# The opening of a two-block fp32 kernel: load order, one split moved to VectorE, and the order of terms in the first product

## The chip, the cores and the metric

One core of a Trainium2 chip runs the whole program. The metric is the device time of one execution in microseconds, the median of a few executions of the same kernel. The engines are named as in the profile: PE is TensorE (PEld its weight loads), DVE VectorE, ACT ScalarE, POOL GpSimd and SP SyncE. A name with a q (SPq, ACTq) is that engine's sequencer issuing a DMA.

## The reference

Two transformer blocks over 256 tokens of width 1024, in fp32. The first block has two layers. Each layer takes six modulation rows from `silu(c) @ ada_w[layer] + ada_b[layer]`, applies a modulated RMS norm, a mixer (retention in layer 0, a gated spatial mixer in layer 1), a second modulated norm and a feed-forward part that picks 16 experts per head and token from 16384. The second block has a hybrid attention and convolution mixer, a cross attention and an MLP. What matters here is only the beginning:

```python
c_act = jax.nn.silu(c)
mod = c_act @ ada_w[layer] + ada_b[layer]
sh1, sc1, g1, sh2, sc2, g2 = jnp.split(mod, 6, axis=-1)
h = modulate(rmsnorm(x, norm_mix[layer]), sh1, sc1)   # h * (1 + sc1) + sh1
...
proj = h @ w_in                                       # retention, 12 chunks of 512 columns
q = rotary(q.reshape(B, S, H, Dk), positions)
```

## The kernel before

**Split products.** Weights arrive in blocks of 512 rows by 512 columns (1 MB). Each block is split into a high part (`ring_high`, written by ACT in `highs`, L2117) and a low part (`ring_low`, the block minus its high part, written over the block itself, by DVE in `lows`, L1293). The tokens are split in the same way into `hT_high` and `hT_low`. A product is the sum of three terms: high weights by high tokens, high weights by low tokens, low weights by high tokens. The ring has four places for blocks (`ring`, R = 4) and four for high parts. PE frees a block with `w_used` or with the end of its sum (`sum_ready`), and SP then loads the next block into the place.

**The opening.** SP issues the loads in one queue: the small table `col` (L513), eight pieces `first` of 1 MB with the first two modulation rows' weights (L515), among them after the second piece the tokens `x` (1 MB, L517) and the identity `ident` (L518), and then four ring blocks (L530). Behind these it waits for `first_used` and goes on with the other modulation rows' weights, `ada` and `mod` (L485).

DVE runs `first_modulations`: each of the pieces is multiplied by its entry of `col` and added to the one before (L1450, L1454, the last piece in two halves L1462). Between the fourth and the fifth piece it waits for the root of the tokens' mean square, which ACT makes of `x` (L2130, L2522), and writes its reciprocal `rstd` (L1459). With that ACT scales the tokens (L2528, `r_h`), PE turns them (`turn_rows`, L791), and ACT takes the turned tiles (L2206, `r_xT`). PE then runs four matmuls on constants (`keep_running`, L775), whose output nothing reads, and waits for the last piece. It sums the rows over the partitions with 16 matmuls of one column (`sum_first_columns`, L767; the profile lists each in two passes, so 32). DVE makes of them `first_cols`, the scale and the shift of each feature (L1468, L1471). ACT writes `hT_high` (L2536) and DVE the full value `r_full` and its low part `hT_low` (L1475, L1303), feature tile by feature tile, eight times.

**The first product.** `first_columns_product` (L746) computes chunk 0 of `ret_in` from blocks 0 and 1. For each block it runs the three terms one after the other, 16 matmuls of 256 columns each. The low part of block 0 is made by POOL (`low_by_pool`, L577), which waits for ACT's high part of that block. The low parts of all other blocks are DVE's. Block 1's stands behind the eighth feature tile, blocks 2 and 3 follow, and then the rotary tables from the positions `r_pos` (L1485 and on), which ACT's queue loads at L2525, before ACT scales the tokens. After that DVE rotates chunk 0 (L1515 to L1521) and makes the low part of block 4, and so on. From chunk 1 on PE runs `columns_product` (L721).

POOL's program starts with the low part of block 0. Behind it stand the loads of the first gain and bias rows (`load_gain_and_bias`: L612, 4 KB, and L607, a row of `norm_mix` spread over 128 partitions, 512 KB). They wait for nothing but the zeroing of the bias row (`bias_zero`, L2092 on DVE). The order on each engine is that of the code: no scheduler moves anything.

Of the kernel before, what the change touches and what calls it, by code (L numbers as in the profile page):

```python
# [17 lines left out]
P = 128  # L18
# [167 lines left out]
def two_blocks(nc, w, out):  # L186
# [42 lines left out]
    low_by_pool = [0]  # L229
    low_by_dve = [i for i in range(limit) if i not in low_by_pool]  # L230
# [3 lines left out]
    with ExitStack() as ctx:  # L234
# [3 lines left out]
        def sem(name):  # L238
            return ctx.enter_context(nc.semaphore(name))
# [109 lines left out]
        w_high, w_low, w_low_pool = sem("w_high"), sem("w_low"), sem("w_low_pool")  # L349
# [161 lines left out]
        @block.sync  # L511
        def _(sp):
            sp.dma_start(col[:], w["cols"]).then_inc(c_in, 16)  # L513
            for k in range(KD):
                sp.dma_start(first_rows[k].rearrange("p a d -> p (a d)"), w["ada_w"][0, k * P:(k + 1) * P, 0:2 * D]).then_inc(first_in[k], 16)  # L515
                if k == 1:
                    sp.dma_start(x[:], w["x"][0].rearrange("(t p) d -> p t d", p=P)).then_inc(x_in, 16)  # L517
                    sp.dma_start(ident[:], w["ident"]).then_inc(cst_in, 16)  # L518
            for i in range(limit):
                if raw_before[i] is not None:  # L520
                    wait_block_free(sp, raw_before[i])
                if i in early:
                    l = query_first.index(i - 4 - early[i] + R)
                    if early[i] == R:
                        sp.wait_ge(sum_ready, SUM[("sgu_out", 1) if l else ("ret_out", 1)] + 1)
                    else:
                        sp.wait_ge(h_ready, h_count(1 + 2 * l, 1, 1))
                if i in behind_rows:
                    sp.wait_ge(dot_ready, behind_rows[i])
                sp.dma_start(raws[raw_at[i]], blocks[i]).then_inc(w_in[raw_at[i]], 16)  # L530
                for j in loaded_after[i]:
                    if j == 6 * KD:
                        sp.wait_ge(x_ready, norm_count(2, 1))
                    load_ada(sp, j)
            for t in range(TT):
                sp.wait_ge(out_ready, t + 1)
                sp.dma_start(out[0, t * P:(t + 1) * P, :], f_out[:, t, :]).then_inc(out_done, 16)
            sp.wait_ge(out_done, 16 * TT)
# [3 lines left out]
        def _(pool):  # L542
# [30 lines left out]
            def lows(blocks_here):  # L573

                for i in blocks_here:
                    pool.wait_ge(w_high, i + 1)
                    nc.gpsimd.tensor_tensor(raw_lows[raw_at[i]], raws[raw_at[i]], ring_high[:, high_at[i]].bitcast(F32), ALU.subtract)\  # L577
                        .then_inc(w_low_pool, 1)

# [38 lines left out]
            lows(low_by_pool[0:1])  # L618
# [25 lines left out]
        def _(pe):  # L644
# [9 lines left out]
            def split(i):  # L654

                if i in low_by_pool:
                    pe.wait_ge(w_low_pool, low_by_pool.index(i) + 1)
                else:
                    pe.wait_ge(w_low, low_by_dve.index(i) + 1)
                return ring_high[:, high_at[i]], raw_lows[raw_at[i]]  # L660
# [66 lines left out]
            def first_columns_product():  # L727
# [4 lines left out]
                for kb in range(2):  # L732
                    i = first_block_of[name] + kb
                    high, low = ring_high[:, high_at[i]], raw_lows[raw_at[i]]
                    for term, (a, b) in enumerate(((high, hT[0]), (high, hT[1]), (low, hT[0]))):
                        if term == 0:
                            pe.wait_ge(w_high, i + 1)
                        elif term == 2:
                            split(i)
                        for k in range(BK):  # L740
                            kk = kb * BK + k
                            if term < 2:
                                pe.wait_ge((t_high, first_low)[term], kk + 1)
                            for nt in range(4):
                                n_tile = slice(nt * P, (nt + 1) * P)
                                mm = nc.tensor.matmul(acc[:, nt // 2, nt % 2 * S:(nt % 2 + 1) * S], a[:, k, n_tile], b[:, kk, :],  # L746
                                                      start=(kk == 0 and nt % 2 == 0 and term == 0), stop=(kk == KD - 1 and term == 2),
                                                      skip_group_check=True)
                    mm.then_inc(sum_ready if kb else w_used, 1)
# [530 lines left out]
        def _(dve):  # L1280
# [6 lines left out]
            def lows(upto):  # L1287

                while split_blocks[0] <= upto:
                    i = split_blocks[0]  # L1290
                    if i not in low_by_pool:
                        dve.wait_ge(w_high, i + 1)
                        did(V.tensor_tensor(raw_lows[raw_at[i]], raws[raw_at[i]], ring_high[:, high_at[i]].bitcast(F32), ALU.subtract),  # L1293
                            w_low, low_by_dve.index(i) + 1)
# [147 lines left out]
            def first_modulations():  # L1442
# [3 lines left out]
                for k in range(KD):  # L1446
# [9 lines left out]
                    if k == 3:  # L1456
# [17 lines left out]
                for k in range(KD):  # L1474
# [3 lines left out]
                    if k % BK == BK - 1:  # L1478
                        lows(k // BK)
# [624 lines left out]
        def _(act):  # L2104
# [420 lines left out]
            act.dma_start(r_pos, bc(w["positions"], [P, S])).then_inc(rope_in, 16)  # L2525
# [6 lines left out]
            highs(0)  # L2532
            act.wait_ge(first_cols_ready, 1)
# [78 lines left out]
```

## Time and profile before

| | us |
|---|---|
| median of 3 runs | 2240.28 |
| lowest and highest | 2239.32, 2241.86 |
| profiled execution, its own time | 2242.59 |
| span of the profile, first to last instruction | 2240.8 |

| engine | busy us | share of the span |
|---|---|---|
| PE | 1973.3 | 88% |
| DVE | 1561.9 | 70% |
| ACT | 1029.4 | 46% |
| POOL | 623.7 | 28% |

The profiled execution's time is 1.8 us longer than its span and 2.31 us longer than the median. The profile names the instructions of one execution with their start, counted from the first instruction. An idle time stands in brackets with what ended it.

### The profile page before, as it was taken

The page shows a single profiled execution, that of the slowest core. Times are in us where ns is not written, and L with a number is a line of the kernel's source. Part 1 is how long each engine was busy: PE and PEld are TensorE (multiplying, and loading weights), DVE is VectorE, ACT ScalarE, POOL GpSimd, SP SyncE. Part 2 cuts the span into 40 slices and gives each one's busy share as a digit, 9 for nine tenths or more (in the row PEclk, how much of TensorE's full clock was granted, in tenths as well). Part 3 has the DMA queues.
Part 4 walks back from the last instruction along what each step waited for, and adds up shares of the span by engine and source line. Part 5 has one row for each costly group of instructions (what it writes and reads, how often), then busy time and mean ns, then how long its engine had stood idle before and what let it go on. Part 6 is the DMA issues. An engine that isn't in the chain of part 4 may idle for free. (4 is left out here: it accounts for less than half of the span.)

```text
span 2240.8 us, 24068 instructions
## 1 busy us (share of the span) xinstructions
PE 1973.3 (88%) x8100; PEld 1242.8 (55%) x8100; DVE 1561.9 (70%) x2944; ACT 1029.4 (46%) x2171; POOL 623.7 (28%) x552
## 2 busy tenths in 40 slices
PE   6999899977778888899999998888888889999998
PEld 5886755422223233479876544334343326888987
DVE  7977787767667775578878767676777655565654
ACT  4344355544444444344444644444455444544443
POOL 1000154534434444100005444444445430200000
PEclk9999999999998999999999999999989999999999
DMA  8895799999999999886669999999999995333553
GB/s 333 302 330 204 283 421 421 421 422 421 421 421 421 422 421 421 326 320 230 231 256 417 418 421 420 421 421 421 421 408 421 422 421 199 127 141 132 188 188 132
DMA packets 112396, 761.24 MB, mean 340 GB/s; under 512 B 12832, under 2 KB 13600, under 8 KB 26128
## 3 DMA queue, kind: packets, MB, share of 16 engines
q0 software_dynamic: 76480, 548.94, 59.1%
q1 hardware_dynamic: 34832, 207.74, 25.2%
q10 hardware_dynamic: 960, 3.01, 0.4%
q8 instruction: 64, 1.05, 0.2%
q14 instruction: 60, 0.49, 0.1%
HBM read 758.60 MB, written 1.05 MB: 339 GB/s over the span
## 5 line engine op out<-in xcount | busy, mean ns | idle before, releaser
L1025 PE MATMUL pair<-uv,p_diag 128*128 128x512 f32 x1352 | 648.5, 614 | 114.1 <-ACT p_diag L2325 112.1
L1705 DVE CUSTOM_DVE_ANT_0 uv<-uv,p_h 128x1024 f32<-128x1024 f32 x338 | 413.5, 1224 | 241.0 <-DMA uv<-in_peer_uv,p_idx 239.9
L569 POOL DMA_INDIRECT uv<-in_peer_uv,p_idx x338 | 396.8, 1174 | 506.8 <-PE pair L1025 372.9
L1025 PEld LDWEIGHTS pair<-uv,p_diag 128*128 128x128 f32 x1352 | 241.7, 192 | 492.8 <-ACT p_diag L2325 276.0
L1293 DVE TENSOR_TENSOR ring_low<-ring,ring_high 128x2048 fp32r<-128x2048 f32 x143 | 326.7, 2298 | 118.3 <-ACT ring_high L2117 116.9
L2317 ACT ACTIVATE p_act<-p_dot 128x1 f32<-128x1 f32 x512 | 103.5, 202 | 627.1 <-DVE p_dot L1705 625.0
L2117 ACT ACTIVATE ring_high<-ring 128x2048 fp32r<-128x2048 f32 x144 | 272.1, 1908 | 185.3 <-DMA ring<-in_ret_w_in 47.7
L721 PE MATMUL pair<-hT_high,ring_high 128*128 128x256 f32 x960 | 287.7, 300 | 2.3 <-DVE ring_low L1293 2.3
L1025 PE MATMUL pair<-uv_high,p_diag 128*128 128x512 f32 x464 | 233.0, 634 | 53.1 <-ACT p_diag L2325 49.5
L721 PE MATMUL pair<-hT_low,ring_high 128*128 128x256 f32 x960 | 272.3, 284 | 0.0
L721 PE MATMUL pair<-hT_high,ring_low 128*128 128x256 f32 x896 | 254.2, 284 | 0.0
L2325 ACT ACTIVATE p_diag<-ident,p_w 128x128 f32<-128x128 f32 x512 | 205.7, 402 | 17.6 <-PE pair L1025 0.6
L1705 DVE CUSTOM_DVE_ANT_0 uv_high<-uv_high,p_h 128x1024 f32<-128x1024 f32 x116 | 142.1, 1225 | 86.2 <-DMA uv_high<-in_peer_uv,p_idx 85.9
L721 PEld LDWEIGHTS pair<-hT_high,ring_high 128*128 128x128 f32 x960 | 184.8, 193 | 14.0 <-issue 12.2
L1025 PEld LDWEIGHTS pair<-uv_high,p_diag 128*128 128x128 f32 x464 | 86.4, 199 | 187.2 <-ACT p_diag L2325 103.7
L721 PEld LDWEIGHTS pair<-hT_low,ring_high 128*128 128x128 f32 x960 | 184.8, 192 | 8.3 <-issue 8.2
L569 POOL DMA_INDIRECT uv_high<-in_peer_uv,p_idx x116 | 129.7, 1118 | 198.7 <-PE pair L1025 171.7
L2321 ACT ACTIVATE p_w<-p_act,p_gate 128x1 f32<-128x1 f32 x512 | 150.7, 294 | 50.1 <-ACT p_act L2317 1.9
L721 PEld LDWEIGHTS pair<-hT_high,ring_low 128*128 128x128 f32 x896 | 172.4, 192 | 0.0
L1025 PE MATMUL pair<-spare,p_diag 128*128 128x512 f32 x232 | 122.5, 654 | 32.2 <-ACT p_diag L2325 32.2
L1705 DVE CUSTOM_DVE_ANT_0 spare<-spare,p_h 128x1024 f32<-128x1024 f32 x58 | 71.0, 1224 | 50.1 <-DMA spare<-in_peer_uv,p_idx 49.9
L673 PE MATMUL pair<-ring_high,hT_high 128*128 128x512 f32 x240 | 97.0, 404 | 5.2 <-DVE ring_low L1293 3.6
(409 smaller groups left out, 2664.7 us busy)
## 6 DMA issues: line engine op xcount, KB each, us to landing
ada<-in_ada_w SPq DMA_DIRECT2D x50, 512.0 KB, 5.9
ring<-in_ret_w_in SPq DMA_DIRECT2D x24, 1024.0 KB, 6.0
ring<-in_sgu_w_in SPq DMA_DIRECT2D x24, 1024.0 KB, 7.6
ring<-in_w_up SPq DMA_DIRECT2D x16, 1024.0 KB, 4.7
ring<-in_w_down SPq DMA_DIRECT2D x16, 1024.0 KB, 4.8
mod<-in_ada_w SPq DMA_DIRECT2D x30, 512.0 KB, 6.0
ring<-in_peer_w_query SPq DMA_DIRECT2D x12, 1024.0 KB, 7.4
ring<-in_sgu_w_out SPq DMA_DIRECT2D x12, 1024.0 KB, 5.1
```

What stands on the lines that cost most here:

```text
L569: nc.gpsimd.indirect_dma_start(uv_rows[SLOT[l][s]].rearrange("p a d -> p (a d)"), None, experts, bass.IndirectOffsetOnAxis(ap=p_idx[:, k:k ...
L673: mm = nc.tensor.matmul(acc[:, t, :], a, b[:, k, :], start=(first and k == 0 and j == 0), stop=(last and k == BK - 1 and j == 2))
L721: mm = nc.tensor.matmul(acc[:, nt // 2, nt % 2 * S:(nt % 2 + 1) * S], a[:, k, n_tile], b[:, kk, :], start=(kk == 0 and nt % 2 == 0 and j = ...
L1025: mm = nc.tensor.matmul(acc[:, half, :], p_diag[:, n % DIAGS, :], v[:, half * 512:(half + 1) * 512], start=(k == 0), stop=(k == PICKS - 1))
L1293: did(V.tensor_tensor(raw_lows[raw_at[i]], raws[raw_at[i]], ring_high[:, high_at[i]].bitcast(F32), ALU.subtract), w_low, low_by_dve.index( ...
L1705: V.tensor_tensor_reduce(out=u, in0=u, in1=p_h[:, s // PICKS, :], scale=1.0, scalar=0.0, op0=ALU.mult, op1=ALU.add, accum_out=p_dot[:, n % ...
L2117: did(A.activation(ring_high[:, high_at[i]], raws[raw_at[i]], ACT.Copy), w_high, i + 1)
L2317: did(A.activation(p_act[:, d:d + 1], p_dot[:, d:d + 1], ACT.Gelu_apprx_tanh))
L2321: did(A.activation(p_w[:, d:d + 1], p_act[:, d:d + 1], ACT.Copy, scale=p_gate[:, s % PICKS:s % PICKS + 1]))
L2325: did(A.activation(p_diag[:, n % DIAGS, :], ident[:], ACT.Copy, scale=p_w[:, d:d + 1]), diag_ready, n + 1)
```

## The change

Six edits, all of which act before the first chunk of `ret_in` is done:

- SP issues `x` ahead of all eight `first` pieces, and `ident` after the first of them.
- DVE writes `rstd` after the second piece, not after the fourth.
- ACT's queue loads the positions after the high part of block 0, not before the scaling of the tokens.
- POOL makes no low part. DVE makes those of blocks 0 and 1, both after the eighth feature tile.
- `first_columns_product` runs the terms in the order high-high and high-low of block 0, high-high and high-low of block 1, then low-high of block 0 and of block 1.
- The semaphore `w_low_pool` is gone, and `w_low` counts every block.

```diff
@@ SP
             sp.dma_start(col[:], w["cols"]).then_inc(c_in, 16)
+            sp.dma_start(x[:], w["x"][0].rearrange("(t p) d -> p t d", p=P)).then_inc(x_in, 16)
             for k in range(KD):
                 sp.dma_start(first_rows[k].rearrange("p a d -> p (a d)"), w["ada_w"][0, k * P:(k + 1) * P, 0:2 * D]).then_inc(first_in[k], 16)
-                if k == 1:
-                    sp.dma_start(x[:], w["x"][0].rearrange("(t p) d -> p t d", p=P)).then_inc(x_in, 16)
+                if k == 0:
                     sp.dma_start(ident[:], w["ident"]).then_inc(cst_in, 16)
@@ POOL
-            lows(low_by_pool[0:1])
             pool.wait_ge(bias_zero, 1)
             modulation_rows(range(2, 8))
@@ PE, first_columns_product
-                for kb in range(2):
+                for kb, term in ((0, 0), (0, 1), (1, 0), (1, 1), (0, 2), (1, 2)):
                     i = first_block_of[name] + kb
...
-                    mm.then_inc(sum_ready if kb else w_used, 1)
+                    if term == 2:
+                        mm.then_inc(sum_ready if kb else w_used, 1)
@@ DVE, first_modulations
-                    if k == 3:
+                    if k == 1:
                         dve.sem_inc(x_ready, TT)
                         dve.wait_ge(root_ready, norm_count(0, 1))
                         did(V.reciprocal(rstd[:], root[:]), rstd_ready, 1)
...
                     low_of(hT_low[:, k, :], hT_high[:, k, :], r_full[:, k, :], signal=(first_low, k + 1))
-                    if k % BK == BK - 1:
-                        lows(k // BK)
+                lows(1)
@@ ACT
-            act.dma_start(r_pos, bc(w["positions"], [P, S])).then_inc(rope_in, 16)
             act.wait_ge(rstd_ready, 1)
...
             highs(0)
+            act.dma_start(r_pos, bc(w["positions"], [P, S])).then_inc(rope_in, 16)
             act.wait_ge(first_cols_ready, 1)
```

The order on the engines where the steps of the prediction lie follows. The number behind `first` is that of its buffer: 52 is the first piece, 59 the last.

SP's queue from its first load on, before:

```order
L513 DMA col<-in_cols 128x89
L515 DMA first_52<-in_ada_w 128x2048
L515 DMA first_53<-in_ada_w 128x2048
L517 DMA x<-in_x 128x2x1024
L518 DMA ident<-in_ident 128x128
L515 DMA first_54<-in_ada_w 128x2048
```

and with the change:

```order
L511 DMA col<-in_cols 128x89
L512 DMA x<-in_x 128x2x1024
L514 DMA first_52<-in_ada_w 128x2048
L516 DMA ident<-in_ident 128x128
L514 DMA first_53<-in_ada_w 128x2048
L514 DMA first_54<-in_ada_w 128x2048
```

`x` moved ahead of two pieces. The third piece and everything behind it have the same loads ahead of them as before.

DVE's pieces around the reciprocal, before:

```order
L1450 TENSOR_SCALAR first_52<-first_52,col 128x2048
L1454 SCALAR_TENSOR_TENSOR first_53<-first_53,col,first_52 128x2048
L1454 SCALAR_TENSOR_TENSOR first_54<-first_54,col,first_53 128x2048
L1454 SCALAR_TENSOR_TENSOR first_55<-first_55,col,first_54 128x2048
L1459 RECIPROCAL rstd<-root 128x2
L1454 SCALAR_TENSOR_TENSOR first_56<-first_56,col,first_55 128x2048
```

and with the change:

```order
L1436 TENSOR_SCALAR first_52<-first_52,col 128x2048
L1440 SCALAR_TENSOR_TENSOR first_53<-first_53,col,first_52 128x2048
L1445 RECIPROCAL rstd<-root 128x2
L1440 SCALAR_TENSOR_TENSOR first_54<-first_54,col,first_53 128x2048
L1440 SCALAR_TENSOR_TENSOR first_55<-first_55,col,first_54 128x2048
```

The reciprocal, for which ACT's scaling and then PE's turning wait, stands two pieces earlier.

PE's program from its start into the first product, before:

```order
L791 MATMUL small<-ident,r_h 128x128 x16
L775 MATMUL small<-ones,ident 128x512 x4
L767 MATMUL small<-ones,first_59 128x1 x16
L746 MATMUL pair<-hT_high,ring_high 128x256 x16
L746 MATMUL pair<-hT_low,ring_high 128x256 x16
L746 MATMUL pair<-hT_high,ring_low 128x256 x16
L746 MATMUL pair<-hT_high,ring_high 128x256 x16
```

and with the change:

```order
L779 MATMUL small<-ident,r_h 128x128 x16
L763 MATMUL small<-ones,ident 128x512 x4
L755 MATMUL small<-ones,first_59 128x1 x16
L733 MATMUL pair<-hT_high,ring_high 128x256 x16
L733 MATMUL pair<-hT_low,ring_high 128x256 x16
L733 MATMUL pair<-hT_high,ring_high 128x256 x16
L733 MATMUL pair<-hT_low,ring_high 128x256 x16
L733 MATMUL pair<-hT_high,ring_low 128x256 x32
```

The two terms with low weights moved to the end of the product. The constant matmuls (128x512) stay right behind the turning, ahead of the sums that wait for the last piece.

## Rows read from the trace of the kernel before

**Rows 1.** Timeline of DVE, opening; start, length, instruction, idle before it and what ended it.

```profile
8.74 2.35 DVE L1454 SCALAR_TENSOR_TENSOR first<-first,col,first 128x2048 f32<-128x2048 f32 x1 [1.23 <-DMA first<-in_ada_w]
...
18.78 0.16 DVE L1459 RECIPROCAL rstd<-root 128x2 f32<-128x2 f32 x1
...
22.51 4.83 DVE L1454 SCALAR_TENSOR_TENSOR first<-first,col,first 128x2048 f32<-128x2048 f32 x2 [1.14 <-DMA first<-in_ada_w]
27.49 2.48 DVE L1462 SCALAR_TENSOR_TENSOR first<-first,col,first 128x1024 f32<-128x1024 f32 x2
...
33.68 2.97 DVE L1475 TENSOR_SCALAR r_full<-r_xT,first_cols 128x256 f32<-128x256 f32 x1
...
37.02 0.41 DVE L1475 TENSOR_SCALAR r_full<-r_xT,first_cols 128x256 f32<-128x256 f32 x1
...
37.87 0.41 DVE L1475 TENSOR_SCALAR r_full<-r_xT,first_cols 128x256 f32<-128x256 f32 x1
...
42.92 6.69 DVE L1293 TENSOR_TENSOR ring_low<-ring,ring_high 128x2048 fp32r<-128x2048 f32 x3
```

**Rows 2.** Timeline of PE, from its first matmul to the third chunk.

```profile
19.84 1.94 PE L791 MATMUL small<-ident,r_h 128*128 128x128 f32 x8 [19.84 <-ACT r_h L2528]
...
23.93 4.09 PE L775 MATMUL small<-ones,ident 128*128 128x512 f32 x8
28.83 4.51 PE L767 MATMUL small<-ones,first 128*128 128x1 f32 x32 [0.81 <-DVE first L1462]
34.37 3.75 PE L746 MATMUL pair<-hT_high,ring_high 128*128 128x256 f32 x16 [1.03 <-ACT hT_high L2536]
37.92 2.51 PE L746 MATMUL pair<-hT_low,ring_high 128*128 128x256 f32 x16
40.27 2.08 PE L746 MATMUL pair<-hT_high,ring_low 128*128 128x256 f32 x16
...
60.64 0.39 PE L721 MATMUL pair<-hT_high,ring_high 128*128 128x256 f32 x1 [1.02 <-DVE ring_low L1293]
```

**Rows 3.** Timeline of POOL, its first work on data.

```profile
31.96 4.54 POOL L577 TENSOR_TENSOR ring_low<-ring,ring_high 128x2048 fp32r<-128x2048 f32 x1 [31.53 <-ACT ring_high L2117]
```

**Rows 4.** DMA queues between 17.5 and 21.5 us; packets, MB, share of 16 engines.

```profile
q1 hardware_dynamic: 155, 1.14, 78.2%
q10 hardware_dynamic: 138, 0.13, 9.7%
```

**Rows 5.** DMA queues between 22 and 30 us.

```profile
q1 hardware_dynamic: 468, 3.41, 100.8%
```

**Rows 6.** DMA queues between 37.8 and 41.6 us.

```profile
q1 hardware_dynamic: 308, 1.07, 71.0%
q0 software_dynamic: 149, 0.48, 31.8%
```

**Rows 7.** Stretches of time for PE; length, PE busy (instructions), granted clock, DMA share, GB/s.

```profile
31.50:32.00 0.50, 0.50 (x5) 0.57 1.10 459
...
240.00:243.00 3.00, 0.10 (x1) 1.00 0.95 360
243.00:243.50 0.50, 0.00 (x0) 0.70 1.43 426
```

**Rows 8.** Timeline of PE between 28 and 30.6 us and between 31.92 and 33.4 us.

```profile
28.83 1.95 PE L767 MATMUL small<-ones,first 128*128 128x1 f32 x16 [0.81 <-DVE first L1462]
...
31.92 1.42 PE L767 MATMUL small<-ones,first 128*128 128x1 f32 x6
```

**Rows 9.** Timeline of ACT, the high parts of the tokens.

```profile
33.62 2.07 ACT L2536 ACTIVATE hT_high<-r_xT,first_cols 128x256 fp32r<-128x256 f32 x4 [1.74 <-DVEq L1473]
...
37.40 2.06 ACT L2536 ACTIVATE hT_high<-r_xT,first_cols 128x256 fp32r<-128x256 f32 x4
```

**Rows 10.** Line L767: matmul durations in ns (min/median/max).

```profile
L767 PE MATMUL small<-ones,first x32: 250/250/353, 28.8 to 33.0; 128*128 128x1 f32 x32
```

**Rows 11.** Timeline of SP, loads of ring blocks 4 to 6.

```profile
42.37 11.85 SPq L530 DMA_DIRECT2D ring<-in_ret_w_in  x3
```

More of the change, by code:

```diff
@@ L228, in two_blocks @@
     high_before = [max((j for j in range(i) if high_at[j] == high_at[i]), default=None) for i in range(limit)]
-    low_by_pool = [0]
-    low_by_dve = [i for i in range(limit) if i not in low_by_pool]
     SLOT, SLOT_BEFORE = pick_slots()
@@ L348, in two_blocks @@
         w_in = [sem(f"w_in{i}") for i in range(R + 2)]
-        w_high, w_low, w_low_pool = sem("w_high"), sem("w_low"), sem("w_low_pool")
+        w_high, w_low = sem("w_high"), sem("w_low")
         t_high = sem("t_high")
@@ L571, in gathers @@
                         .then_inc(landed[l, s][0], 16)
[L573 to L578, printed above, removed]
             def convolution():
@@ L654, in split @@
             def split(i):
[L656 to L659, printed above, removed]
+                pe.wait_ge(w_low, i + 1)
                 return ring_high[:, high_at[i]], raw_lows[raw_at[i]]
@@ L731, in first_columns_product @@
                 acc = sum_of(name)
-                for kb in range(2):
+                for kb, term in ((0, 0), (0, 1), (1, 0), (1, 1), (0, 2), (1, 2)):
                     i = first_block_of[name] + kb
                     high, low = ring_high[:, high_at[i]], raw_lows[raw_at[i]]
[L735 to L748, printed above, removed]
-                    mm.then_inc(sum_ready if kb else w_used, 1)
+                    a, b = ((high, hT[0]), (high, hT[1]), (low, hT[0]))[term]
+                    if term == 0:
+                        pe.wait_ge(w_high, i + 1)
+                    elif term == 2:
+                        split(i)
+                    for k in range(BK):
+                        kk = kb * BK + k
+                        if term < 2:
+                            pe.wait_ge((t_high, first_low)[term], kk + 1)
+                        for nt in range(4):
+                            n_tile = slice(nt * P, (nt + 1) * P)
+                            mm = nc.tensor.matmul(acc[:, nt // 2, nt % 2 * S:(nt % 2 + 1) * S], a[:, k, n_tile], b[:, kk, :],
+                                                  start=(kk == 0 and nt % 2 == 0 and term == 0), stop=(kk == KD - 1 and term == 2),
+                                                  skip_group_check=True)
+                    if term == 2:
+                        mm.then_inc(sum_ready if kb else w_used, 1)
             def sum_mod(v):
@@ L1290, in lows @@
                     i = split_blocks[0]
[L1291 to L1294, printed above, removed]
+                    dve.wait_ge(w_high, i + 1)
+                    did(V.tensor_tensor(raw_lows[raw_at[i]], raws[raw_at[i]], ring_high[:, high_at[i]].bitcast(F32), ALU.subtract), w_low, i + 1)
                     split_blocks[0] += 1
```

## The prediction

> **What bounds the kernel now.** I read the timelines of DVE and PE over the first 62 us, then the DMA queues by stretch, then the granted clock, and last who waited for whom up to 200 us. All edits lie in the opening, so the question is what sets the start of the third chunk of `ret_in`, at 60.64 us [rows 2]. From there on PE stands still only once up to the end of retention's chunks, so what the opening gains or loses is carried on unchanged.
>
> The reader is to see a chain in four links. First, DMA: DVE waits for the pieces of the first modulation rows (1.14 us at 22.51), its steps of 2.35 us fit between their landings, and the last piece is taken up at 27.49, just as it lands [rows 1]. The queue moves 3.41 MB in 8 us, 426 GB/s, so a piece of 1.05 MB takes 2.46 us [rows 5]. Second, the 32 one-column passes on PE, from 28.83 to 33.34 [rows 2]. Third, DVE from 33.68 without a gap: eight feature tiles until 42.92, three low parts (6.69), the rotary tables, chunk 0's rotation and block 4's low part, for which PE stands 1.02 us at 60.64 [rows 1, 2]. Fourth, in that chain the first tile's operation takes 2.97 us where the later ones take 0.41, because POOL's low part runs from 31.96 to 36.50 and DVE gets on when it ends [rows 1, 3].
>
> **The change part by part.**
>
> *Tokens first.* The last piece has the same loads of SP ahead of it as before. The second piece lands one piece later. It was taken up at 8.74 [rows 1], so now at 11.2 plus the 1.4 of the next paragraphs, 12.6; it is done at 15.0, and the reciprocal follows there instead of at 18.78. DVE loses nothing, since for the third piece it still waits for DMA. The end of PE's constant matmuls, 23.93 + 4.09 = 28.02, lay 9.2 us behind the reciprocal [rows 1, 2] and so goes to about 24.2. On the path this gives nothing, because the sums wait for the last piece.
>
> *Positions later.* The load of 128 KB runs in ACT's queue, q10. While it did, q1 moved 1.14 MB in 4 us, where 426 GB/s would have given 1.70: 0.56 MB or 1.3 us for 0.13 MB [rows 4, 5]. It now runs behind the last piece: **-1.3 us**. DVE wants the positions at 49.5, some 17 us after the new issue, so that wait stays hidden. Ring blocks 2 and 3 may come 1.3 us later; ACT takes them after 39.4 [rows 9], and they landed before that.
>
> *POOL's queue.* What this edit moves besides the low part are the two loads behind it, bias row and `norm_mix`, 0.53 MB in all. They now go out at about 3 us, into the stream of the pieces. When they ran before, q1 moved 1.07 MB in 3.8 us instead of 1.62, 1.3 us lost for 0.48 MB, so 1.4 us for the whole [rows 5, 6]: **+1.4 us** on the last piece. It would be nothing only if they fell into the first 3 us, when the queues have not filled; bounds 0 and +1.4, and I take the upper one, as POOL waits for DVE to zero the bias row before it issues them. SP's and POOL's later loads keep their order.
>
> *Low parts on DVE.* Without POOL the first tile takes 0.41, a saving of 2.56. But a tile every 0.85 us [rows 1] now outruns ACT. The fifth low part could start at 33.68 + 4 x 0.85 + 0.5 = 37.6, and ACT's fifth high part, which stands behind block 1's, starts at 37.40 and takes some 0.6 [rows 9]: 0.4 to 0.5 are lost. The eight tiles take 6.8 + 0.5 = 7.3 us, and the low parts start at 41.0 instead of 42.92, 1.9 earlier. There are four of them now instead of three, each 6.69 / 3 = 2.2: **+0.3 us** for everything behind.
>
> *Terms.* PE's first term takes 3.55 (34.37 to 37.92), a term at full clock 1.9 [rows 2]. Three more terms bring it to about 43.7. Block 0's low part is ready at 43.2 and block 1's at 45.4, when PE wants it at 45.6. PE is done at 47.5 instead of 47.9, which only makes its wait at 60.64 longer, since DVE ends that one. Cost nothing; without the cover it would be 0.1 or 0.2. The price of the new order is that block 0's place comes free after the fifth term, at 45.6 and not at 42.37 [rows 11], so block 4 is loaded 3.2 us later. DVE ends its low part just before 60.64, so starts it near 58.3, and ACT needs some 2 ahead of it: there are 10 us for a load whose queue is empty.
>
> *The clock.* This is the term that decides. PE has dense work until 28.02 now, stands 0.8 us, runs the one-column passes, and in their midst, shortly after 31.5, the granted clock falls from 2.4 to 1.2 GHz. In another place PE stands from 240.1 to beyond 243.5, and the clock falls within that gap, in its last half microsecond [rows 7]. With the change dense work ends at about 24.2 and the sums start at about 28.9: a gap of 4.7 us with nothing in it, longer than that second one, so the clock should have fallen before the sums start. At full clock 16 passes take 1.95, less the length of the last (0.25) a pass every 0.113; at half clock 6 take 1.42, less 0.35, one every 0.214 [rows 8, 10]. All 32 at half clock: 31 x 0.214 + 0.35 = 7.0 instead of 4.51: **+2.5 us**. Bounds: 0, if the fall comes behind them, and +2.5. I take +2.5, since the gap of 4.7 is longer than the one in which the rows show a fall.
>
> The Trainium skill speaks against this term: in "TensorE: Matmul & The Clock Gate", section "LDWEIGHTS (loading the stationary operand)", a weight load takes its columns divided by 1.2, in ns, with no word of the clock. By that the 32 loads of 128 columns would cost an estimated 3.4 us at either clock, this term would vanish, and the sum would be +0.4. The measured spacing of 0.214 us at half clock does not agree with it, so the sum goes by the row.
>
> *Sum.* -1.3 + 1.4 + 2.5 + 0.3 = +2.9 us. Against the profiled execution's own 2242.59 that is 2245.5. The median of the runs lies 2.31 lower, at 2240.28, so **2243.2**.
>
> **The rivals.** What this kernel's measurement can tell from no change is about 0.2%, 4.5 us.
>
> *A. The clock holds.* The sums keep full clock for all or much of their time. For it: in the opening the clock held from 28.02 to 31.5 with only one-column passes, and a fall 3.5 us behind 24.2 leaves little before 28.9; if dense work ends a microsecond later than I reckon, part of the sums keeps full clock. Against it: PE is wholly idle in this gap. The sum is -1.3 + 1.4 + 0.3 = +0.4, 2240.7. If POOL's loads are also hidden, -1.0, 2239.3. That would count as no change too.
>
> *B. Early loads are free, the clock falls.* -1.3 + 0 + 2.5 + 0.3 = +1.5, 2241.8.
>
> *C. Slower by more than 0.2%: a cold first product.* If the clock stays at half beyond the first term, each further pass of the first product costs 0.214 instead of 0.12. PE has 1.0 us of slack [rows 2] and 0.4 more from this change; behind that every pass is on the path. It decides from about 32 passes on: 32 x 0.094 = 3.0, less 1.4, plus 2.9 gives 4.5. For the five terms, 80 passes: 7.5 - 1.4 + 2.9 = +9.0, 2249.3. For it: PE has been without dense work for longer. Against it: in the rows the second term is already mostly at full speed (2.51 for 16) after one term of dense work, and the passes are as dense as before.
>
> *D. Faster by more than 0.2%.* The change would have to return the whole stall of 2.56, the 1.3 of the positions and more; the fourth low part takes the first away. The profile has no other wait before 60.64 that it could free.
>
> *E. The change does nothing where it is measured*, because a wait further on absorbs the shift: PE stands from 240.1 to beyond 243.5 for a ring block [rows 7]. That wait is fed by SP, DVE and PE, which all come later by the same amount, so it shifts and does not shrink. Result within 0.5 of 2240.3.
>
> **How the numbers follow.** The forecast (+2.9) has 0.5, A 0.2, B 0.13, E 0.06, C 0.07, D 0.04. All but C and D lie within 0.2%: 0.89. The predicted time is the likeliest case's, 2243.2. The range runs from A's lower end, 2239.3, less 1.0 for the spread of the medians (2239.3 to 2241.9), to the forecast plus 1.6 for a cold stretch that reaches beyond the first term, plus 1.0: 2238.3 to 2245.8.
>
> **What would show it.** In the changed kernel's profile: the last piece is taken up within 0.3 us of 27.5 (DMA terms cancel); the load of `norm_mix` is issued near 3 us; the constant matmuls end near 24; the granted clock is half before 28.9, and the sums take 7 us instead of 4.5; the first `r_full` takes 0.4; the fifth low part waits for ACT; four low parts end about 0.3 later than three did, apart from the shift; PE starts the third chunk near 63.5. The forecast is wrong if the sums run at full clock, if the last piece lands more than 1 us off, or if PE waits inside the first product.

## The result and the profile after

| | before | changed |
|---|---|---|
| median, us (15 runs each, same chip) | 2240.31 | 2244.59 |
| lowest and highest | 2238.58, 2244.22 | 2243.21, 2247.25 |
| profiled execution, its own time | 2242.59 | 2243.57 |
| span of its profile | 2240.8 | 2241.8 |

The ratio of the medians is 1.0019, with an interval of 1.0012 to 1.0025: 2.7 to 5.6 us slower, 4.28 by the medians. The interval leaves out 1, so the change is a small loss and not nothing. It is within the 0.2% that the prediction calls no change, near its upper edge. The predicted 2243.2 was 1.4 us too low, and the range 2238.3 to 2245.8 holds the result. Against the runs that it started from (2240.28) the forecast was +2.9 us.

VectorE's timeline of the changed kernel (start, length, instruction, idle time before it and what ended it):

```profile
13.54 2.35 DVE L1440 SCALAR_TENSOR_TENSOR first<-first,col,first 128x2048 f32<-128x2048 f32 x1 [2.36 <-DMA first<-in_ada_w]
15.81 0.16 DVE L1445 RECIPROCAL rstd<-root 128x2 f32<-128x2 f32 x1
...
28.45 2.48 DVE L1448 SCALAR_TENSOR_TENSOR first<-first,col,first 128x1024 f32<-128x1024 f32 x2
...
37.11 0.41 DVE L1461 TENSOR_SCALAR r_full<-r_xT,first_cols 128x256 f32<-128x256 f32 x1
...
41.55 0.43 DVE L1289 TENSOR_TENSOR hT_low<-r_full,hT_high 128x256 fp32r<-128x256 f32 x1 [0.53 <-ACT hT_high L2521]
...
44.42 8.89 DVE L1280 TENSOR_TENSOR ring_low<-ring,ring_high 128x2048 fp32r<-128x2048 f32 x4
```

The last piece is taken up 0.96 us later than before (27.49, [rows 1]). The first `r_full` takes 0.41 and no longer 2.97. The fifth low part waits 0.53 for ScalarE, and there are four low parts of blocks in a row where there were three.

TensorE's timeline:

```profile
20.96 4.12 PE L763 MATMUL small<-ones,ident 128*128 128x512 f32 x8
29.79 6.99 PE L755 MATMUL small<-ones,first 128*128 128x1 f32 x32 [4.71 <-DVE first L1448]
37.80 3.75 PE L733 MATMUL pair<-hT_high,ring_high 128*128 128x256 f32 x16 [1.02 <-ACT hT_high L2521]
41.35 2.50 PE L733 MATMUL pair<-hT_low,ring_high 128*128 128x256 f32 x16
...
47.53 4.00 PE L733 MATMUL pair<-hT_high,ring_low 128*128 128x256 f32 x32
...
51.37 0.28 PE L708 MATMUL pair<-hT_high,ring_high 128*128 128x256 f32 x1
...
64.41 0.39 PE L708 MATMUL pair<-hT_high,ring_high 128*128 128x256 f32 x1 [1.36 <-DVE ring_low L1280]
```

The constant matmuls end at 25.08, then TensorE stands for 4.71 us, and the one-column sums take 6.99 us where they took 4.51 [rows 2]. The first product runs without a wait, its two low-weight terms together at the end, and the second chunk follows it at 51.37. Before, the second chunk started here:

```profile
47.94 0.28 PE L721 MATMUL pair<-hT_high,ring_high 128*128 128x256 f32 x1
```

The third chunk starts at 64.41 instead of 60.64: **+3.77 us**.

Stretches of time (length, busy time of PE, PEld, DVE, ACT and POOL, granted clock, DMA share, GB/s):

```profile
28.00:28.50 0.50, 0.00 (x0) 0.00 (x0) 0.37 (x2) 0.00 (x0) 0.00 (x0) 1.00 0.86 360
28.50:29.00 0.50, 0.00 (x0) 0.00 (x0) 0.50 (x1) 0.00 (x0) 0.00 (x0) 0.66 1.14 475
29.00:30.00 1.00, 0.21 (x1) 0.21 (x2) 1.00 (x2) 0.00 (x0) 0.00 (x0) 0.50 0.99 410
```

The granted clock falls from 2.4 to 1.2 GHz while TensorE is idle, some 0.8 to 1.3 us before the sums start at 29.79. All 32 passes run at half clock. Before, it fell in their midst, after 31.5 [rows 7].

POOL's load of `norm_mix`, with the change and before:

```profile
3.02 0.56 POOL L598 DMA_DIRECT2D gain<-in_norm_mix  x1
```

```profile
37.12 0.56 POOL L607 DMA_DIRECT2D gain<-in_norm_mix  x1
```

The DMA queues between 6.3 and 10 us (packets, MB, share of 16 engines), with the change and before:

```profile
q1 hardware_dynamic: 194, 0.77, 50.9%
q0 software_dynamic: 160, 0.50, 45.2%
```

```profile
q1 hardware_dynamic: 305, 1.52, 99.4%
```

POOL issues `norm_mix` at 3.02 and no longer at 37.12. Beside this load SP's queue q1 moves 0.77 MB in 3.7 us, where 426 GB/s would be 1.58. Between 17.5 and 21.5 us, where the positions had left it 1.14 MB [rows 4], q1 now has the DMA engines to itself:

```profile
q1 hardware_dynamic: 231, 1.70, 100.9%
```

**Where the 3.77 us come from.** The last piece +0.96. The sums 6.99 - 4.51 = +2.48. VectorE from its first `r_full` to the end of the low parts: 44.42 + 8.89 - 37.11 = 16.20, before 42.92 + 6.69 - 33.68 = 15.93, so +0.27. Together 3.71. The start of the first tile follows the sums' end by 0.33 or 0.34 us in both.

**What becomes of them.** SP's last load of `ret_in` goes out at 156.58 us, before at 152.81, still +3.77. A wait further on does not swallow the shift. In these two executions the difference then changes: the first `early_scores` load goes out at 260.65 against 258.37, and the ends lie only 1.0 apart. The medians differ by 4.28, so the later changes belong to single executions. The kernel before alone spreads over 7.5 us in 33 runs (2237.63 to 2245.12).

### The profile page after: what moved, and what is told of

The parts are those of the page before. It is cut to its first block and busy times, and to the rows that moved or that the text cites. A ratio compares the mean times of both kernels' runs of the same rounds, so it can differ in the third digit from the quotient of the medians.

```text
span 2241.8 us, 24068 instructions
## 1 busy us (share of the span) xinstructions
PE 1976.3 (88%) x8100; PEld 1245.3 (56%) x8100; DVE 1561.3 (70%) x2945; ACT 1029.4 (46%) x2171; POOL 625.4 (28%) x551
## 5 line engine op out<-in xcount | busy, mean ns | idle before, releaser
L1013 PE MATMUL pair<-spare,p_diag 128*128 128x512 f32 x232 | 121.7, 650 | 31.3 <-ACT p_diag L2310 29.5
```

Of the source, the lines that this page charges most:

```text
L1013: mm = nc.tensor.matmul(acc[:, half, :], p_diag[:, n % DIAGS, :], v[:, half * 512:(half + 1) * 512], start=(k == 0), stop=(k == PICKS - 1))
```

## The experiments

The twelve versions were timed in groups of four, each group against runs of the kernel before beside it. The table has the readings of each profiled execution (us), then the medians' difference from the kernel before and the ratio. "Last load" is the shift of SP's last load of `ret_in` against 152.81. That is the measure of what the opening costs.

| run | last piece | sums | third chunk | last load | median, difference | ratio [interval] |
|---|---|---|---|---|---|---|
| before | 27.49 | 4.51 | 60.64 | 0 | | |
| changed | 28.45 | 6.99 | 64.41 | +3.77 | +4.28 | 1.0019 [1.0012, 1.0025] |
| e9_after | 28.24 | 6.98 | 64.20 | +3.56 | +5.07 | 1.0022 [1.0013, 1.0031] |
| e1_fill | 28.20 | 5.09 | 62.27 | +1.63 | +2.46 | 1.0011 [1.0002, 1.0020] |
| e2_hold | 26.58 | 6.99 | 62.55 | +1.91 | +1.56 | 1.0006 [0.9997, 1.0015] |
| e3_both | 26.34 | 4.47 | 59.79 | -0.84 | +1.89 | 1.0007 [0.9998, 1.0016] |
| e10_both | 26.40 | 3.63 | 59.26 | -1.38 | +2.80 | 1.0008 [0.9999, 1.0017] |
| e8_high | 26.41 | 4.65 | 59.60 | -1.03 | +2.27 | 1.0008 [0.9999, 1.0017] |
| e4_tokens | 28.19 | 6.99 | no wait there | +2.35 | +2.38 | 1.0009 [1.0000, 1.0018] |
| e5_pos | 26.42 | 3.63 | 59.57 | -1.08 | -0.88 | 0.9996 [0.9987, 1.0005] |
| e11_pos | 26.27 | 3.63 | 59.44 | -1.20 | +0.21 | 0.9997 [0.9988, 1.0006] |
| e6_loads | 28.69 | 3.73 | 61.86 | +1.22 | +2.21 | 1.0011 [1.0002, 1.0020] |
| e7_terms | 28.19 | 6.99 | no wait there | +5.07 | +6.39 | 1.0031 [1.0019, 1.0042] |
| e12_lows | 26.41 | 3.63 | 59.87 | -0.78 | +0.10 | 0.9999 [0.9990, 1.0008] |

An interval reaches some 1.5 us to either side in the row of the changed kernel and 2.0 or more in the others. So a difference of 1 us between two rows is read from the traces alone.

### e9_after: the changed kernel once more

> The changed kernel once more, for a second execution in the profile and times in the same call as the next three. Theory (what the opening loses is carried to the end): third chunk's first matmul at 64.4 us, median 3.8 to 4.3 above the kernel before. Rival (the median moves by as much between calls as the variants differ): the median is less than 2 or more than 6 above it.

The opening repeats to 0.2 us (64.20). The median was 5.07 above the kernel before, where up to 4.3 was expected: 0.8 outside the theory's bounds and well inside the interval. The rival's bounds (under 2, over 6) it did not reach. TensorE's sums, and a stretch of time around their start:

```profile
29.58 6.98 PE L755 MATMUL small<-ones,first 128*128 128x1 f32 x32 [4.16 <-DVE first L1448]
```

```profile
29.50:30.00 0.50, 0.42 (x2) 0.42 (x3) 0.50 (x2) 0.00 (x0) 0.00 (x0) 0.58 0.88 361
```

The granted clock is 1.00 up to 29.5 and 0.58 in the half microsecond behind, so it fell near 29.6, just as the sums began. In the first execution it fell some 1.1 us ahead of them. The whole term was paid in both, but here with nothing to spare.

### e1_fill: dense work in the gap

Nine constant matmuls in place of four; the profile lists each in two passes. (The expectations of e8_high and e10_both say ten, and mean these nine.)

```diff
-            keep_running(("first_mod", 0), 4)
+            keep_running(("first_mod", 0), 9)
```

> The changed kernel with nine constant matmuls instead of four ahead of the one-column sums, so that TensorE has dense work until about 29.4 instead of 25.1 us. Theory (the clock: the gap ahead of the sums costs 2.5 of the 3.8 us by which the third chunk starts later): the granted clock is full at the sums, they take 4.5 instead of 7.0 us, the third chunk starts near 61.9 instead of 64.4, and the median falls by 2.5 us to about 2242.1. Rival (the sums' length is covered by something else, or the time is lost elsewhere): the sums get short, but the third chunk moves by less than 1 us and the median stays at 2244.6.

TensorE's timeline:

```profile
20.75 8.30 PE L763 MATMUL small<-ones,ident 128*128 128x512 f32 x18
29.54 5.09 PE L755 MATMUL small<-ones,first 128*128 128x1 f32 x32 [0.49 <-DVE first L1448]
```

The sums take 1.90 us less. The granted clock falls between 31.5 and 32.0 (0.65 there), in their midst as before the change. The third chunk comes 2.14 us earlier than in the changed kernel; of this 0.25 is the last piece (28.20), which came at 28.24 in e9_after without any edit. The median stands 2.46 above the kernel before and no longer 4.28, a fall of 1.8 where 2.5 was expected. This is the test of the clock term, and it holds: without the gap the term is gone but for 0.6 us.

### e2_hold: POOL's first loads out of the stream

```diff
+            pool.wait_ge(w_high, 1)
             pool.wait_ge(bias_zero, 1)
             modulation_rows(range(2, 8))
```

> The changed kernel in which GpSimd's first loads (bias row and norm_mix) again wait for the high part of block 0. Theory (these loads sit in the stream of the first pieces and cost 1.9 us there, against 1.3 us gained by the positions): the last piece is taken up at about 26.5 instead of 28.45, the third chunk starts near 62.5 with the sums still at half clock (7 us), and the median falls by 1.9 us to about 2242.7. Rival (the loads' place costs nothing, the pieces come later because the tokens are ahead of them): the last piece stays at 28.4 and the median at 2244.6.

```profile
14.15 12.29 DVE L1441 SCALAR_TENSOR_TENSOR first<-first,col,first 128x2048 f32<-128x2048 f32 x5
26.58 2.48 DVE L1449 SCALAR_TENSOR_TENSOR first<-first,col,first 128x1024 f32<-128x1024 f32 x2
```

The last piece comes 1.87 us earlier, and the third chunk 1.86. The sums stay at 6.99. So the two terms, early loads and clock, are separate.

### e3_both and e10_both: both edits, twice

> Both: nine constant matmuls and the first loads held until the high part of block 0. Theory: the terms add up. Third chunk at 64.4 - 2.5 - 1.9 = 60.0, 0.6 earlier than in the kernel before; median near 2239.7, no change against before. Rival (they overlap): third chunk later than 61, median above 2241.5.

TensorE in e3_both:

```profile
18.85 8.66 PE L764 MATMUL small<-ones,ident 128*128 128x512 f32 x18
27.68 4.47 PE L756 MATMUL small<-ones,first 128*128 128x1 f32 x32 [0.18 <-DVE first L1449]
...
59.79 0.39 PE L709 MATMUL pair<-hT_high,ring_high 128*128 128x256 f32 x1 [1.48 <-DVE ring_low L1281]
```

The opening did what was expected: 59.79 us, 4.62 less than the changed kernel and 0.85 less than the kernel before. The median did not: 2242.54, only 2.05 below the changed kernel and 1.89 above the kernel before. So it was run again.

> The changed kernel with ten constant matmuls and POOL's first loads held, once more: its opening was 4.6 us shorter than the changed kernel's, its median only 2.0 below. Theory (chance of the executions): opening at 59.8 us again, and the median now 0.9 below the kernel before, 4.7 below the changed kernel in this call. Rival (a part of the gain is lost in a later stage, in every execution): median again 1 to 3 above the kernel before, and the SP loads of this execution show it between the same two stages as in the first.

The opening was 59.26, and the median 2.80 above the kernel before: the first theory, chance, failed. The second execution's loads do not settle the place. In the shifts of SP's loads against the one profiled execution of the kernel before, e3_both loses 1.5 us between 1062 and 1069 us and 1.3 between 1192 and 1562, and e10_both 1.6 and 1.5. But the first of these steps is also in the profiled executions of the changed kernel, e5_pos and e11_pos (1.4 each), and the second, of about 1.4, in those of the changed kernel and e5_pos. And ahead of the first step, between 1055 and 1062, each of these runs gains 1.4 to 2.2, which points to the one execution with which all are compared. Between 1037 and 1048 e10_both loses 1.2 and e8_high 1.3, and e3_both nothing. Part of the opening's gain is missing at the end in e3_both, e10_both and e8_high, by 2.7 to 4.2 us. Where it goes stays open.

### e8_high: block 1's split behind the feature tiles

```diff
-                if k == BK - 1:
+                if k == KD - 1:
                     highs(1)
```

> The changed kernel with ten constant matmuls instead of five in the gap and POOL's first loads held until ring block 0's high part (both as in the run that had both), and ACT's split of ring block 1 (highs(1)) behind all eight feature tiles instead of behind four. Theory: the fifth low part of the features no longer waits 0.5 us for ACT, so VectorE reaches its split of block 0 0.5 us earlier, and the third chunk starts at 59.3 instead of 59.8 us; the median is 0.5 us below the run that had both (2242.0 by its median of 2242.5, which isn't to be told apart; the trace decides). Rival: block 1's high part comes 3 us later and TensorE or VectorE waits for it instead, third chunk at 59.8 or later.

VectorE waits for ScalarE at the first tile only (0.23). From its first `r_full` to the third chunk it takes 59.60 - 32.73 = 26.87 us. In the changed kernel that is 64.41 - 37.11 = 27.30, in e10_both 59.26 - 31.96 = 27.30. The 0.43 is the fifth low part's wait (0.52 in e10_both) less the 0.09 that lies ahead of each of the other low parts. The sums were 0.18 longer than in e3_both, which hides half of the gain in the third chunk's start. Nobody waited for block 1's high part instead.

### e5_pos and e11_pos: the positions alone

```diff
-            act.dma_start(r_pos, bc(w["positions"], [P, S])).then_inc(rope_in, 16)
             act.wait_ge(rstd_ready, 1)
...
             highs(0)
+            act.dma_start(r_pos, bc(w["positions"], [P, S])).then_inc(rope_in, 16)
```

> The kernel before, with one part of the change alone: ACT issues the load of the positions (r_pos) behind the first split of the ring (highs(0)) instead of ahead of the normalised tokens. Theory (the positions cost SP's stream of first pieces the bytes that the queue lost in 17.5 to 21.5 us, 1.3 us): last piece used at 26.2 us instead of 27.5, first one-column sums at 27.5 instead of 28.8, third chunk's first matmul at 59.3 instead of 60.6 us, median 1.3 us below the kernel before. Rival (the pieces are bound by VectorE's chain or by the size of the stream, not by this transfer): last piece at 27.5 and third chunk at 60.6, median unchanged. Rival (positions late for the rotary tables): VectorE waits near 38 to 42 us and the third chunk starts after 61.

> The kernel before with the positions behind the first split, once more. Theory (opening 1.07 us shorter, carried to the end): third chunk at 59.6 us, median 1.1 below the kernel before. Rival (no gain at the end): median within 0.3 of it.

In e5_pos VectorE, then TensorE:

```profile
26.42 2.48 DVE L1462 SCALAR_TENSOR_TENSOR first<-first,col,first 128x1024 f32<-128x1024 f32 x2
...
32.14 3.44 DVE L1475 TENSOR_SCALAR r_full<-r_xT,first_cols 128x256 f32<-128x256 f32 x1
```

```profile
23.91 4.42 PE L775 MATMUL small<-ones,ident 128*128 128x512 f32 x8
28.17 3.63 PE L767 MATMUL small<-ones,first 128*128 128x1 f32 x32
...
59.57 0.39 PE L721 MATMUL pair<-hT_high,ring_high 128*128 128x256 f32 x1 [1.02 <-DVE ring_low L1293]
```

The last piece comes 1.07 us earlier and not 1.3, and the third chunk moves by the same 1.07. In e11_pos the figures are 1.22 and 1.20. The rotary tables do not wait. The sums end at 31.80, 1.5 earlier than before, yet only 1.07 arrives: VectorE's first tile now stands 3.44 us instead of 2.97, since it gets on when POOL's low part ends. With POOL's low part in place the third chunk starts 30.7 us after block 0 lands, whatever the sums do within limits: 59.57 - 28.89 here, 60.64 - 29.97 before, 61.86 - 31.16 in e6_loads. At the end of the kernel the gain is not to be told from nothing: -0.88 and +0.21.

### e6_loads: the early loads alone

`norm_mix` and the first bias row go out ahead of POOL's low part, everything else is as before the change.

```diff
-            lows(low_by_pool[0:1])
             pool.wait_ge(bias_zero, 1)
-            modulation_rows(range(2, 8))
+            modulation_rows(range(2, 3))
+            pool.dma_start(mod_gain, bc(gain_rows.pop(3), [P, D])).then_inc(mod_gain_in, 16)
+            lows(low_by_pool[0:1])
+            modulation_rows(range(3, 8))
```

> The kernel before, with POOL's first bias row and the gain row norm_mix (0.5 MB each) loaded ahead of its low part instead of behind it; nothing else moves. Theory (a POOL load of 0.5 MB in 3 to 10 us takes 0.8 MB from SP's queue, 1.9 us of its stream): last piece used at 29.4 us instead of 27.5, third chunk's first matmul at 62.5 instead of 60.6, median 1.9 above the kernel before. The prediction's own figure for this term was 1.4 us: last piece 28.9, third chunk 62.0. Rival (what was lost early is given back, since the stream ends at the same total of bytes): last piece at 27.5 to 28.0, median unchanged; then the last piece's lateness in the changed kernel comes from another part of it.

The last piece was taken up at 28.69, +1.20. The expected 1.9 missed, and the prediction's 1.4 was nearer. VectorE's third piece, in e6_loads and before:

```profile
15.70 4.83 DVE L1459 SCALAR_TENSOR_TENSOR first<-first,col,first 128x2048 f32<-128x2048 f32 x2 [3.98 <-DMA first<-in_ada_w]
```

```profile
14.02 4.84 DVE L1454 SCALAR_TENSOR_TENSOR first<-first,col,first 128x2048 f32<-128x2048 f32 x2 [2.92 <-DMA first<-in_ada_w]
```

There the delay is 1.68, and 0.5 of it is gone by the last piece. The DMA queues of e6_loads between 17.5 and 21.5 us show where:

```profile
q1 hardware_dynamic: 209, 1.52, 93.1%
q10 hardware_dynamic: 100, 0.10, 9.2%
```

Beside 0.10 MB of positions q1 moved 1.52 MB, where the kernel before shows 1.14 beside 0.13 [rows 4]. Up to 24 us, when the last 0.03 MB of positions are through, q1 is 0.29 MB short of 426 GB/s here (0.7 us), and 0.56 MB before (1.3 us). The positions were cheaper by 0.6. The same two loads cost 1.20 us in this order of transfers and 1.87 in the changed kernel's (changed against e2_hold). The rival "given back" was wrong in the main: about 0.5 came back, block 0 landed 1.19 us later and the third chunk started 1.22 later.

### e4_tokens: tokens and reciprocal alone

The kernel before, with `x` ahead of all pieces and the reciprocal behind the second, as in the change's first two edits.

> The kernel before with two edits of the six alone: tokens ahead of the first piece and the reciprocal after the second piece. Theory: the last piece is taken up at 27.5 as before, but the constant matmuls end near 23, the clock is at half when the sums start, they take 7.0 us, and the third chunk starts near 63.1; median +2.5 us, about 2242.8. Rival (loading the tokens earlier gains, or costs, by itself): third chunk within 1 us of 60.6 and median within 1 us of 2240.3.

VectorE and POOL in e4_tokens:

```profile
18.34 9.71 DVE L1454 SCALAR_TENSOR_TENSOR first<-first,col,first 128x2048 f32<-128x2048 f32 x4 [1.65 <-DMA first<-in_ada_w]
28.19 2.48 DVE L1462 SCALAR_TENSOR_TENSOR first<-first,col,first 128x1024 f32<-128x1024 f32 x2
...
33.44 3.75 DVE L1471 TENSOR_TENSOR first_cols<-first_cols,col 128x8 f32<-128x8 f32 x1
```

```profile
32.66 4.50 POOL L577 TENSOR_TENSOR ring_low<-ring,ring_high 128x2048 fp32r<-128x2048 f32 x1 [32.23 <-ACT ring_high L2117]
```

The constant matmuls end at 22.8, TensorE stands 6.70 us, and the sums take 6.99: the early tokens alone bring the clock term. The last piece came 0.70 us late, which the expectation did not have. ACT issues the positions at 9.32 now, not 14.17, and VectorE waits 1.65 us for the piece behind them. The 3.75 us of an operation on 8 columns are a stall beside POOL's low part, from which it gets on at 37.1, as that ends. It costs little, because the sums end only at 36.5. In this layout the half clock is partly hidden behind POOL: the shift is 2.35 us.

### e7_terms: the old order of the terms

```diff
-                for kb, term in ((0, 0), (0, 1), (1, 0), (1, 1), (0, 2), (1, 2)):
+                for kb, term in ((0, 0), (0, 1), (0, 2), (1, 0), (1, 1), (1, 2)):
```

> The changed kernel with the terms of the first chunk in the order of the kernel before: block 0's low-weight term ahead of block 1's terms, with both low parts still on VectorE behind all eight feature tiles. Theory: TensorE then waits for block 0's low part (VectorE ends it near 46.7 us) before the second half of its terms; 4 terms of 1.92 us follow (block 0's third and block 1's three), so that the chunk ends near 54.6 instead of 53.5 us, the rest of its work moves with it, and the third chunk starts at 64.4 to 65.8 us: the move of the low-weight terms is worth 0 to 1.4 us to the changed kernel. Median 0 to 1.4 us above the changed kernel (2244.6 to 2246.0). Rival (VectorE's split of ring block 3 sets the third chunk's start, and it doesn't move): 64.4 us and 2244.6.

```profile
46.50 2.18 PE L733 MATMUL pair<-hT_high,ring_low 128*128 128x256 f32 x16 [3.05 <-DVE ring_low L1280]
...
52.36 2.08 PE L733 MATMUL pair<-hT_high,ring_low 128*128 128x256 f32 x16
```

TensorE waits 3.05 us for block 0's low part and is done with the first product at 54.4, against 51.5 in the changed kernel. (The expectation's 53.5 for the latter was wrong.) From there it is the bound itself and shows no wait at the third chunk. SP's last load goes out at 157.88, 1.30 later than in the changed kernel, within the expected 0 to 1.4.

### e12_lows: low parts, terms and positions, without the rest

The changed kernel with `x` and the reciprocal back in their old places, and POOL's first loads held as in e2_hold.

> The changed kernel with two of its parts undone: the tokens are loaded behind the second piece again, with the reciprocal behind the fourth, and POOL's first loads are held until ring block 0's high part. What is left of the change are the positions behind the first split, both first low parts on VectorE and the order of the terms. Theory: TensorE's constant matmuls end at 28, the sums keep full clock (3.6 to 4.5 us), the last piece is used at 26.4; VectorE has no stall beside POOL (3.0 us less), waits 0.5 for ACT and does one low part more (2.2), 0.3 us less than the run with the positions alone, so that the third chunk starts at 59.2 us and the median is 1.4 below the kernel before. Rival (the low parts on VectorE cost more than the stall): third chunk at 59.9 to 60.6.

TensorE's timeline:

```profile
23.89 4.87 PE L764 MATMUL small<-ones,ident 128*128 128x512 f32 x8
28.59 3.63 PE L756 MATMUL small<-ones,first 128*128 128x1 f32 x32
...
59.87 0.39 PE L709 MATMUL pair<-hT_high,ring_high 128*128 128x256 f32 x1 [1.47 <-DVE ring_low L1281]
```

The third chunk starts at 59.87, not at 59.2. VectorE's part (59.87 - 32.56 = 27.31) is that of e10_both (27.30), and 0.12 shorter than in e5_pos with POOL's low part (59.57 - 32.14 = 27.43). But the constant matmuls took 4.87 us and ended at 28.7, a microsecond after the first half of the last piece was ready, and the sums stood behind them. In e5_pos they took 4.42, with the same loads and the same matmuls ahead of them, so the edits give no reason for the longer time. With VectorE's own low parts nothing hides that. With POOL's low part it was hidden. At the end the kernel is as fast as the one before (+0.10).

None of the versions beats the kernel before by more than its interval.

## Why the prediction was right

The forecast was +2.9 us by four terms. The opening measured +3.77 and the medians +4.28. Of the miss of 1.4 on the median, 0.9 is in the opening. The other 0.5 comes after it and is within the interval.

**Clock, predicted +2.5, measured +2.48.** The largest term came as reckoned: a gap of 4.71 us (predicted 4.7), a fall of the granted clock within it, a spacing of (6.99 - 0.35) / 31 = 0.214 us per pass. e1_fill takes the gap away and 1.90 of it is gone. Rival A (the clock holds) is out for these executions. But it was close: in e9_after the clock fell only as the sums began, so that the whole +2.5 rather than a part of it has some luck in it. B (early loads free) is out by e2_hold. The Trainium skill's rule, in "TensorE: Matmul & The Clock Gate", section "LDWEIGHTS (loading the stationary operand)", that a weight load takes its columns over 1.2 in ns, would have kept the sums at one length. The trace does not agree: the same 32 passes take 3.63 us at full clock (e5_pos) and 6.99 at half.

**VectorE, predicted +0.3, measured +0.27.** The stall is gone, ScalarE is outrun by 0.53 (predicted 0.4 to 0.5), and one more low part takes 2.2. A wait of 0.23 for ScalarE at the first tile is not in the prediction and takes little. The stall itself is VectorE waiting for POOL. The Trainium skill's "SBUF — State Buffer", section "Who interferes with whom", says that the two share a pair of ports which one of them holds for a whole instruction. The trace agrees: operations of 0.17 to 0.41 us took 2.97 to 3.76 beside POOL's low part and ended with it.

**DMA, predicted -1.3 + 1.4 = +0.1 on the last piece, measured +0.96.** This is the term that was mis-sized, and nearly all of the miss. The prediction wrote that the last piece is taken up within 0.3 us of 27.5. It was 28.45, just inside the 1 us at which the prediction would have called itself wrong. The runs split it, in the order in which one edit is added to another: the positions -1.07 (e5_pos against before), the tokens, with the low parts and terms that move no transfer so early, +0.16 (e2_hold against e5_pos, 26.58 - 26.42), the loads +1.87 (changed against e2_hold). The sum is +0.96. The step that failed scaled the loads' price from the stretch of 37.8 to 41.6 us, 1.3 us for 0.48 MB [rows 6]. In the early stretch 0.50 MB took 0.81 MB, 1.9 us, from q1. And each price depends on what else is in flight: the loads cost 1.20 in the old order, the positions 1.07 behind the old order of pieces and 1.6 with the tokens first (28.19 - 26.58, e4_tokens against e2_hold, which differ in POOL's low part and the terms too, neither of which moves a transfer before 28 us). Prices taken one by one do not add up.

**Terms, predicted nothing, and a small slack.** TensorE ran through the first product. Its wait at the third chunk grew from 1.02 to 1.36. The prediction had 0.4 more too, but for a wrong reason, and that is luck. It let TensorE end the first product 0.4 earlier (47.5 for 47.9), since it took the second term of the new order at full clock, 1.9. That term takes 2.35 and 2.34 from start to start, and the whole product 13.57 (34.37 to 47.94, 37.80 to 51.37). The wait grew because VectorE's way from the end of the sums to the third chunk grew, from 27.30 to 27.63. What the prediction did not price is the other direction: with both low parts behind all tiles, the old order would have cost 1.3 us (e7_terms). The new order belongs to the move of the low parts and only pays for it.

**Rivals C and E.** The clock was back at full in the second term (0.84 between 42 and 43, 1.00 after), the second term took 2.50 as before, and no pass beyond it was slow. In e9_after the second term took 3.00 and still nothing behind it was late, within the slack that the prediction names. C is out. The shift is whole at 156.58, where E wanted it swallowed. But E has something: between the opening and the end the shift does not carry over one to one. In ten of the thirteen rows of the table it does within 1.6 us, nine of them on the late side. In e3_both, e10_both and e8_high it does not, and why was not found.

**Predicted signs that were off.** The constant matmuls ended at 25.1, not 24.2, since the second piece was taken up at 13.54 and not 12.6. The loads cost 1.9 there too. The last piece came late by the same amount, so the gap kept its length.

**Which half is worth what.** The tokens and the reciprocal save nothing and bring the clock term. POOL's queue brings the 1.87. The low parts on VectorE with the new terms are about neutral by themselves (e12_lows against e5_pos: +0.30 at the third chunk, +0.42 from late sums and -0.12 on VectorE). They also take away the cover: before, POOL's low part hid up to 2.6 us of the sums.

## What to carry to other kernels

An earlier input for an engine that then has nothing to do until a later one moves its dense work ahead and leaves the gap in front of the part that matters. Look at where the granted clock falls relative to that part. When an instruction is taken out of a queue, list everything that stood behind it: here two loads went out 34 us earlier, into the stream on which the opening waits. Price a transfer in the stretch into which it falls. The same 0.5 MB cost 1.2 to 1.9 us at the last piece.

## What the runs showed of the hardware

The granted clock's fall is not at the same place in executions of the same kernel: e3_both had it between 30 and 31 us (0.74), with sums of 4.47 us, and e10_both between 31.5 and 32 (0.71), with sums of 3.63. The constant matmuls had ended at 27.5 in the one and at 28.2 in the other:

```profile
30.00:31.00 1.00, 1.00 (x9) 1.00 (x8) 0.14 (x1) 0.73 (x1) 0.00 (x0) 0.74 1.05 434
```

```profile
31.50:32.00 0.50, 0.12 (x2) 0.03 (x1) 0.21 (x2) 0.10 (x1) 0.50 (x2) 0.71 0.94 393
```

The same eight passes of constant matmuls took 3.70 us in e2_hold, 4.12 in the changed kernel and 4.87 in e12_lows, all with a granted clock of 1.00 on record. What made the difference no row shows. And 0.13 MB of positions, spread over 128 partitions, took 1.1 to 1.6 us from a queue that moves 426 GB/s. Their bytes alone would be 0.3 us.
